# A token-mixing block in fp32 on one core: the input read by feature, and the first two key blocks computed unit by unit in turns

**Profile.** The page is one execution under the profiler, slowest core; times in us unless marked ns, Lnnn a source line. Parts: engine busy times, 40 slices in busy tenths (PEclk is TensorE's granted clock), DMA queues, the critical chain, the costliest instruction groups (busy, mean ns, idle before and its releaser), DMA issues.

```text
span 2537.2 us, 41222 instructions
## 1 busy us (share of the span) xinstructions
PE 2524.5 (100%) x14843; PEld 2298.3 (91%) x14843; DVE 1807.2 (71%) x2126; ACT 1332.2 (53%) x1598; POOL 78.1 (3%) x81
## 2 busy tenths in 40 slices
PE   9999999999999999999999999999999999999998
PEld 8899999999999999998989999999999898898997
DVE  7668877667666678866797666666889666575665
ACT  6547555444444455544675555555554444454444
POOL 1000020000000002200000000000100000000000
PEclk9999999999999999999999999999999999999999
DMA  7764666666666666776456666666666666666665
GB/s 233 211 197 150 207 199 199 205 195 204 201 200 201 201 200 196 220 217 191 153 188 202 202 203 200 199 198 203 194 199 221 209 200 203 203 199 201 197 207 166
DMA packets 462940, 505.83 MB, mean 199 GB/s; under 512 B 17963, under 2 KB 415544, under 8 KB 462712
## 3 DMA queue, kind: packets, MB, share of 16 engines
q1 hardware_dynamic: 461548, 502.83, 63.7%
q10 hardware_dynamic: 1292, 1.65, 0.2%
HBM read 502.31 MB, written 3.68 MB: 199 GB/s over the span
## 4 chain that ended last, share of the span: by engine, by line
PE 99%; DVE 0%; ACT 0%; issue 0%; POOL 0%; ACTq 0%; POOLq 0%; DVEq 0%
PE acc L599 53%; PE acc L601 26%; PE acc L615 6%; PE acc L617 6%; PE acc L616 6%; PE misc L746 0%; PE misc L867 0%; PE misc L731 0%; PE misc L648 0%; PE misc L700 0%; PE misc L748 0%; PE misc L853 0%; PE misc L838 0%; PE misc L846 0%; PE misc L668 0%
## 5 line engine op out<-in xcount | busy, mean ns | idle before, releaser
L1259 DVE TENSOR_TENSOR wsp<-raw,wsp 128x1024 fp32r<-128x1024 f32 x944 | 1160.8, 1241 | 511.1 <-ACT wsp L915 478.4
L599 PE MATMUL acc<-xs,wsp 128*128 128x512 f32 x4224 | 1390.3, 383 | 1.0 <-issue 1.0
L915 ACT ACTIVATE wsp<-raw 128x1024 fp32r<-128x1024 f32 x944 | 994.7, 1059 | 673.2 <-PE acc L601 412.3
L601 PE MATMUL acc<-xs,wsp 128*128 128x256 f32 x4224 | 1151.3, 273 | 0.0
L599 PEld LDWEIGHTS acc<-xs,wsp 128*128 128x128 f32 x4224 | 798.4, 189 | 112.8 <-issue 1.6
L601 PEld LDWEIGHTS acc<-xs,wsp 128*128 128x128 f32 x4224 | 810.9, 192 | 0.6
L599 PE MATMUL acc<-hs,wsp 128*128 128x512 f32 x1536 | 504.2, 382 | 0.0
L601 PE MATMUL acc<-hs,wsp 128*128 128x256 f32 x1536 | 418.7, 273 | 0.0
L599 PEld LDWEIGHTS acc<-hs,wsp 128*128 128x128 f32 x1536 | 290.3, 189 | 40.4
L601 PEld LDWEIGHTS acc<-hs,wsp 128*128 128x128 f32 x1536 | 294.9, 192 | 0.0
L926 ACT ACTIVATE corr<-acc 128x512 f32<-128x512 f32 x203 | 121.3, 598 | 286.1 <-PE acc L601 285.8
(11 more groups left out here) (242 smaller groups left out, 1469.0 us busy)
## 6 DMA issues: line engine op xcount, KB each, us to landing
raw<-in_w_in SPq DMA_DIRECT2D x224, 512.0 KB, 4.5
raw<-in_mlp_w_up SPq DMA_DIRECT2D x128, 512.0 KB, 4.1
raw<-in_mlp_w_down SPq DMA_DIRECT2D x128, 512.0 KB, 4.6
raw<-in_w_mlp_up SPq DMA_DIRECT2D x128, 512.0 KB, 3.9
raw<-in_w_mlp_down SPq DMA_DIRECT2D x128, 512.0 KB, 4.4
raw<-in_gla_w_in SPq DMA_DIRECT2D x96, 512.0 KB, 4.3
raw<-in_gla_w_out SPq DMA_DIRECT2D x32, 512.0 KB, 4.4
raw<-in_w_out SPq DMA_DIRECT2D x32, 512.0 KB, 4.2
```

The costliest lines, as they stand in the source:

```text
L599: pe.matmul(bank(g, j), w_part(0, slot)[:, t, cols], taking_turns(x[:, k0 + k]), start=start, stop=False, skip_group_check=True)
L601: ins = pe.matmul(acc[:, g, j, 1], w_part(1, slot)[:, t, cols], taking_turns(x[:, k0 + k, 0]), start=False, stop=stop, skip_group_check=True)
L915: act.activation(w_part(0, slot), raw[:, slot], ACT.Copy).then_inc(hi_done, 1)
L1259: dve.tensor_tensor(w_part(1, slot), raw[:, slot], w_part(0, slot).bitcast(F32), ALU.subtract).then_inc(lo_done, 1)
```

**Old kernel.**

| | before |
|---|---|
| median of 3 runs | 2539.24 us (2538.81 to 2540.82) |
| the profiled execution's own time | 2539.22 us |
| its span in the trace | 2537.2 us |
| PE busy | 2524.5 us (100%) |
| DVE busy | 1807.2 us (71%) |
| ACT busy | 1332.2 us (53%) |
| granted TensorE clock | 0.999 |
| bytes moved by DMA | 505.83 MB, mean 199 GB/s |
| share of PE in the chain that ended last | 99% |

**Computes.**

```python
def _rmsnorm(x, g):
    xf = x.astype(jnp.float32)
    y = xf * lax.rsqrt(jnp.mean(xf * xf, axis=-1, keepdims=True) + EPS)
    return (y * g.astype(jnp.float32)).astype(x.dtype)

proj = h @ w_in                       # h = _rmsnorm(x, gla_norm), w_in 2048 x 6160
q, k, v, r, g_low = jnp.split(proj, ...)
log_a = jax.nn.log_sigmoid((g_low @ w_gate_up + b_gate).astype(jnp.float32)) / GLA_GATE_TEMP
```

**Modification.** The host hands over the input also transposed (`xt`), the 16 gate columns of `gla_w_in` repacked (`wg`), and all short parameter vectors packed in one array (`par`). The features go straight to `xres` through ScalarE's queue in five loads; token rows are still loaded, for the squares alone, through SyncE's queue behind the key weights. TensorE's transposes and the copies of their results are gone. The first two key blocks are computed in turns: unit 0 of both, then unit 1 of both, and so on, with the first unit loaded and split in two halves. The order of splits, squares, corrections and hooks on ScalarE and VectorE around these blocks is new.

```diff
+def packed_rows(inputs):
+
+    par = np.zeros((P, 2 * P), np.float32)
+    for name, (r, k) in ROWS.items():
+        par[:, r:r + k] = inputs[name].reshape(k, P).T
+    return par
...
-        def parameters(names):
-            for name in names:
-                r, k = ROWS[name]
-                sp.dma_start(stage[r % P:r % P + k, r // P], a[name].rearrange("(r p) -> r p", p=P)).then_inc(par_landed, 16)
-
-        for q in range(4):
-            cols = slice(q * UK * P, (q + 1) * UK * P)
-            sp.dma_start(xtok[:, :, cols], a["x"][:, cols].rearrange("(j p) n -> p j n", p=P)).then_inc(x_landed[q], 16)
-            load(a["gla_w_in"], UK * P * q, KEYW, 0, q)
-        sp.dma_start(wg_raw[:], a["gla_w_in"][:, 2 * KEYW + 2 * VALW:].rearrange("(t p) n -> p t n", p=P)
-                     ).then_inc(wg_landed, 16)
-        others = list(ROWS)[1:]
-        for u in range(4):
-            load(a["gla_w_in"], UK * P * u, KEYW + NB, 1, u)
-            parameters(others[4 * u:4 * u + 4])
+        def first_keys(u, g):
+            load(a["gla_w_in"], UK * P * u, KEYW + g * NB, (2 * u + g) // SLOTS, (2 * u + g) % SLOTS)
+
+        def token_rows(j):
+            sp.dma_start(xtok[:, j], a["x"][j * P:(j + 1) * P]).then_inc(rows_landed[j], 16)
+
+        half = a["gla_w_in"][0:UK * P, KEYW:KEYW + NB].rearrange("(t p) n -> p t n", p=P)
+        sp.dma_start(raw[:, 0, 0:2], half[:, 0:2]).then_inc(half_landed, 16)
+        sp.dma_start(raw[:, 0, 2:4], half[:, 2:4]).then_inc(raw_landed[0], 16)
+        first_keys(0, 1)
+        first_keys(1, 0)
+        first_keys(1, 1)
+        first_keys(2, 0)
+        first_keys(2, 1)
+        first_keys(3, 0)
+        token_rows(0)
+        first_keys(3, 1)
+        token_rows(1)
+        sp.dma_start(wg_raw[:], a["wg"].rearrange("p (t n) -> p t n", t=KT)).then_inc(wg_landed, 16)
+        sp.dma_start(par[:, KT:2 * P], a["par"][:, KT:2 * P]).then_inc(par_landed, 16)
         sp.wait_ge(wgu_clear, 1)
...
-        pe.wait_ge(gain_landed, 16)
-        pe.transpose(M[3][:, 0, 0:KT], stage[0:KT, 0], ident[0:KT, 0:KT]).then_inc(par_mm, 1)
-
-        def inputs(u):
-
-            for i in ((0, 1, 2, 3, 4, 5), (6, 7), (), ())[u]:
-                if i % 2 == 0:
-                    pe.wait_ge(x_landed[i // 2], 16)
-                if i == 3:
-                    pe.wait_ge(par_done, 1)
-                if i >= 4:
-                    pe.wait_ge(split_done, i - 3)
-                    if i % 2 == 0:
-                        pe.wait_ge(x_kept_act, i // 2 - 1)
-                    else:
-                        pe.wait_ge(x_kept, (i - 3) // 2)
-                for t in range(2):
-                    for j in range(TT):
-                        k = 2 * i + t
-                        ins = pe.transpose(M[i % 4][:, t, j * P:(j + 1) * P], xtok[:, j, k * P:(k + 1) * P], ident[:])
-                ins.then_inc(x_mm, 1)
+        def first_keys():
+
+            for u in range(4):
+                for g in range(2):
+                    n = 2 * u + g
+                    slot = n % SLOTS
+                    for t in range(UK):
+                        k = UK * u + t
+                        if t == 0:
+                            if n == 0:
+                                pe.wait_ge(lo_half, 1)
+                            else:
+                                pe.wait_ge(lo_done, n + 1)
+                        if t == 2 and n == 0:
+                            pe.wait_ge(lo_done, 1)
+                        if t % 2 == 0:
+                            pe.wait_ge(split_done, k // 2 + 1)
+                        for j in range(2):
+                            cols = slice(j * P, j * P + P)
+                            pe.matmul(bank(g, j), w_part(0, slot)[:, t, cols], taking_turns(xs[:, k]), start=(k == 0),
+                                      stop=False, skip_group_check=True)
+                            ins = pe.matmul(acc[:, g, j, 1], w_part(1, slot)[:, t, cols], taking_turns(xs[:, k, 0]),
+                                            start=False, stop=(k == KT - 1), skip_group_check=True)
+                    ins.then_inc(unit_used, 1)
 
         def first_norm():
 
             pe.wait_ge(diag_ready, 1)
-            pe.wait_ge(x_kept, 4)
-            pe.wait_ge(x_kept_act, 4)
             pe.wait_ge(const_done, 2)
             for j in range(TT):
                 ins = pe.matmul(M[0][:, 0, j * P:(j + 1) * P], ones[:], h[:, 0, j * P:(j + 1) * P], start=True, stop=True,
                                 skip_group_check=True)
             ins.then_inc(norm_mm, 1)
-
-            pe.wait_ge(par_landed, 16 * (len(ROWS) - 1))
-            pe.wait_ge(split_done, PAIRS)
-            pe.transpose(M[3][:, 0, 0:ROWS_A], stage[0:ROWS_A, 0], ident[0:ROWS_A, 0:ROWS_A])
-            pe.transpose(M[3][:, 1, 0:ROWS_B], stage[0:ROWS_B, 1], ident[0:ROWS_B, 0:ROWS_B]).then_inc(par_mm, 1)
 
...
         def straight(name, i, b, rnd, g):
-            mid = first_norm if (name, i) == ("gk", 1) else None
-            before = inputs if (name, i) == ("gk", 0) else None
+            if name == "gk" and i < 2:
+                if i:
+                    first_keys()
+                    first_norm()
+                    hooks(name, i)
+                return
             if name == "gv":
                 values(b, rnd, g, PAIR0["x1"], mid=relative_positions if i == 0 else None)
                 return
-            gemm(b, units_of(rnd, 0, 4), g, xs, split_upto(PAIR0["x1"]), mid=mid, before=before, mid_unit=3)
+            gemm(b, units_of(rnd, 0, 4), g, xs, split_upto(PAIR0["x1"]))
             hooks(name, i)
...
-        act.dma_start(stage[0:KT, 0], a["gla_norm"].rearrange("(r p) -> r p", p=P)).then_inc(gain_landed, 16)
+        def features(q, k, n):
+            src = a["xt"][k * P:(k + n) * P].rearrange("(k p) t -> p k t", p=P)
+            act.dma_start(xres[:, k:k + n], src).then_inc(x_landed[q], 16)
+
+        features(0, 0, 2)
+        act.dma_start(par[:, 0:KT], a["par"][:, 0:KT]).then_inc(gain_landed, 16)
+        features(1, 2, 2)
+        features(2, 4, 4)
         act.wait_ge(const_done, 4)
         act.activation(xsum[:, 0:1], cst[:, 0:1], ACT.Copy)
-        act.wait_ge(par_done, 1)
-        for i in range(PAIRS):
-            act.wait_ge(x_mm, i + 1)
-            for j in range(2):
-                ins = act.activation(xs[:, 2 * i + j, 0], M[i % 4][:, j], ACT.Copy, scale=prm("gla_norm", 2 * i + j))
-            ins.then_inc(hi_ready, 1)
-            if i % 2 == 0:
-                split_hi(0, i // 2)
-            else:
-                act.wait_ge(split_done, i)
-                act.activation(xres[:, 2 * i - 2:2 * i], M[(i - 1) % 4], ACT.Copy).then_inc(x_kept_act, 1)
-
-        def first_evac(g):
+        def high(q, *pairs):
+            act.wait_ge(x_landed[q], 16)
+            for i in pairs:
+                for k in (2 * i, 2 * i + 1):
+                    ins = act.activation(xs[:, k, 0], xres[:, k], ACT.Copy, scale=prm("gla_norm", k))
+                ins.then_inc(hi_ready, 1)
+
+        act.wait_ge(gain_landed, 16)
+        high(0, 0)
+        act.wait_ge(half_landed, 16)
+        act.activation(w_part(0, 0)[:, 0:2], raw[:, 0, 0:2], ACT.Copy).then_inc(hi_half, 1)
+        high(1, 1)
+        act.wait_ge(raw_landed[0], 16)
+        act.activation(w_part(0, 0)[:, 2:4], raw[:, 0, 2:4], ACT.Copy).then_inc(hi_done, 1)
+        features(3, 8, 4)
+        split_hi(0, 1)
+        high(2, 2, 3)
+        split_hi(0, 2)
+        split_hi(0, 3)
+        features(4, 12, 4)
+        high(3, 4, 5)
+        split_hi(1, 0)
+        split_hi(1, 1)
+        high(4, 6, 7)
+        split_hi(1, 2)
+        split_hi(1, 3)
+
+        def first_evac():
 
             def token_squares(j):
-                for q in range(4):
-                    act.wait_ge(x_landed[q], 16)
+                act.wait_ge(rows_landed[j], 16)
                 own.done(act.activation(xsquare[:], xtok[:, j], ACT.Square, accum_out=xsum[:, j:j + 1]))
 
-            split_hi(1, 0)
-            split_hi(1, 1)
             token_squares(0)
-            split_hi(1, 2)
+            split_hi(2, 0)
             token_squares(1)
-            split_hi(1, 3)
             act.activation(rcol[:], xsum[:], ACT.Sqrt, scale=1.0 / D, bias=cst[:, 0:1]).then_inc(std_done, 1)
-            act.wait_ge(unit_used, SLOTS)
-            act.activation(corr[:, g], acc[:, g, :, 1], ACT.Copy).then_inc(corr_ready, 1)
+            split_hi(2, 1)
+            gla_hooks("gk", 0)
+            split_hi(2, 2)
+            for g in range(2):
+                act.wait_ge(unit_used, 7 + g)
+                act.activation(corr[:, g], acc[:, g, :, 1], ACT.Copy).then_inc(corr_ready, 1)
+            split_hi(2, 3)
+            gla_hooks("gk", 1)
 
...
-        dve.wait_ge(par_mm, 1)
-        dve.tensor_copy(par[:, 0:KT], M[3][:, 0, 0:KT]).then_inc(par_done, 1)
-        dve.wait_ge(par_done, 1)
-        for i in range(PAIRS):
-            dve.wait_ge(hi_ready, i + 1)
-            for j in range(2):
```

(114 more changed lines are left out.)

**Estimate beforehand.** TensorE was taken to bound the kernel. Unit landing at 27 to 28.5 us, ScalarE's and VectorE's chain, then 3.5 us of gate product put the third key block at 38 to 39 us; forecast 2538.5 us, range 2534.6 to 2541.2.

**Outcome.** The kernel needs nearly the same time, 0.18% more.

The changed kernel takes 2544.35 us (median of 22 runs, 2543.47 to 2545.34) against 2539.24 us before (22 runs, 2538.78 to 2540.93): a ratio of 1.0018, 95% interval 1.0012 to 1.0024, so 5.1 us slower. The profiled execution took 2544.48 us.

What follows compares the result with a forecast made beforehand.

Steps and rivals of the forecast that it cites:

- the time at which the third key block starts: On TensorE, after the gate product: forecast at 38 to 39 us, against 38.17 us in the kernel before.
- the landing of a weight unit: First unit of round 2, queued behind the token rows: 9.4 MB moved through it, forecast at 27 to 28.5 us.
- the duration of the gate product: On TensorE, between the first keys and the third key block: 3.5 us, starting near 34.5 to 35.5 us.
- the chance that some of the early start remains: Before the third key block: if the loads run faster than thought, up to 4 us of gain remain.
- The 32 transposes go, and the keys end near 29.5 instead of 34 us: First two key blocks on TensorE: without transposes, a gain of 4.5 to 5 us taken alone.
- The first key product: Start of TensorE's key work: forecast at 7.2 us instead of 11.75, needing 256 KB of features and 256 KB of weights.
- The early start is waited away in front of the norm and the gate product: TensorE before the third key block: keys end 4.5 to 5 us earlier, yet that block starts at 38 to 39 us.
- The chain behind the unit's landing: ScalarE's split 1.07, squares 2.1, table load and root 1.6, split 1.07, gate weights 0.84, then VectorE's part 0.45 us.
- The forecast's slower case: Rows and packed gate weights land 5 us later: third key block near 44 us, kernel about 2545 us; slower had chance 0.04.

**Why the prediction was wrong.**

The forecast was 2538.5 us with a range of 2534.6 to 2541.2, a change too small to matter; it came out at 2544.35 us, 5.1 us slower than before and above the range. The step that failed is the time at which the third key block starts: 38 to 39 us were forecast and 43.42 measured, because two terms of that sum were too small, the landing of a weight unit and the duration of the gate product. (By that sum itself the kernel would take 2539.1 to 2540.1 us; the forecast was put lower for the chance that some of the early start remains.)

The main cause: TensorE finished the first two key blocks 3.1 us earlier (30.9 against 34.0 us) and then stood idle for 4.4 us for the tokens' 1/rms. ScalarE, working in program order, was waiting until 29.9 us for a weight unit queued behind 2.1 MB of token rows, with the squares of the second rows, landed at 27.0 us, behind that wait. After the idle stretch TensorE's granted clock was 0.50, and the gate product took 6.3 us instead of 3.75. The third key block, the first work after the change that both kernels share, started at 43.42 instead of 38.17 us, which is the whole of the 5.2 us by which the span grew. With the squares, the root and the gate weights taken ahead of that split on ScalarE and VectorE, and no other difference, the kernel took 2538.09 us; with the token rows' loads left out (the squares then summed over the features, so the 1/rms is not the reference's) and the order as it was, 2536.94 us.

Point by point:

- The 32 transposes go, and the keys end near 29.5 instead of 34 us: right in kind. The first key product was put at 7.2 and started at 8.03 us, and the key products from about 8.4 to 11.8 us ran at the half clock (0.64 us a pair of matmuls instead of 0.33). The keys ended at 30.9 us. This cost nothing in the end, since TensorE waited anyway.
- The early start is waited away in front of the norm and the gate product: right; this is the mechanism. The chain behind the unit's landing was sized well: 7 to 7.5 us were forecast from there to the gate product, and 7.2 us were measured (29.9 to 37.13).
- The weight unit that ScalarE waits for, the first of round 2, lands at 27 to 28.5 us: mis-sized. It landed at 29.9 us. The count of 9.4 MB up to and with that unit, at 0.38 to 0.40 MB per us, gives 26.8 to 27.8 us, and the trace agrees with the rate: 9.43 MB had moved by 27.7 us. What failed is the step from bytes to landing, that the unit is there once as many bytes have moved as stand up to and with it. By 29.9 us 10.24 MB had moved, so some 0.8 MB of the units issued behind it (the next at 19.81 us, 0.5 us after it) had gone through before it was complete. The miss is worth 1.4 to 2.9 us.
- The gate product takes 3.5 us of TensorE: mis-sized. The profile before gives 3.75 us from its start to the third block's, and that was of a TensorE that had not been idle. After 4.4 us of idle time the granted clock was 0.50, and it took 6.3 us. With the same wait filled by products that nobody reads, the gate product started at the same time and took 3.75 us, and the kernel took 2542.25 us, 2.1 us less. That is still 3 us slower than before and above the range, so neither term explains the miss alone; with both as measured the sum is 29.9 + 7.2 + 6.3 = 43.4 us.
- The forecast's slower case put the third block near 44 us and the kernel at about 2545 us, should the token rows and gate weights land 5 us late. It met the place and the time by luck: the gate weights had landed at 25.4 us and the rows at 27.0, the late load was the weight unit, by at most 2.9 us, and 2.5 of the 5.25 us by which the third block came later were the clock.

Of the clock, the Trainium skill's "TensorE: Matmul & The Clock Gate", "Part 1: The HAM clock gate", says that idling brings the engine back to half of its clock and sustained work restores it. The trace agrees: 0.50 after the 4.4 us of idle time, 1.00 again in the window from 43 us, after some 5.5 us of gate product. The sum of the prediction left this out.

**What to carry to other kernels.**

A load that is waited for early in an engine's program but stands late in its queue holds up everything behind it in that program, however ready: before more bytes are put on a queue, find who waits in order for what is behind them, and let independent work that the path needs (here the norm) go first. A gain at the start of a stage counts only as far as the next joint; follow the new start through to the first instruction that both kernels share, here the third key block. And a wait of some us put in front of TensorE is priced with the clock of what follows it, not with the wait alone: here 4.4 us of waiting brought 2.5 us more.

**What was not expected of the hardware.**

- The half clock followed idle time that was not long: 2.7 us between the warm-up products and the first key product, with key products at 0.50 from about 8.4 to 11.8 us. In the four experiments 2.7 to 2.8 us there had the same effect (0.50 in the window from 10 to 11 us). In the kernel before, gaps of at most 1.56 us between TensorE's products in the first 12 us left it at 1.00.
- It did not follow a gap a little shorter: with the norm alone moved forward, 0.42 and then 2.25 us of idle time just before the gate product left it at 1.00.
- The changed kernel's runs differ, and the longer ones have the lower clock: their spans go from 2541.4 us at a mean granted clock of 0.999 to 2543.2 us at 0.996. Why the clock fell further in some runs than in others is not shown.
